# Twelve first projection tiles run in quarters of the contraction between the adaLN tiles

## What was changed

Three j of u, b, c and zb, twelve tiles, are no longer run as whole tiles. They are run as twelve "parts": part p holds quarter p // 3 of the contraction of the four tiles of j = p % 3, and fills one ring slot of 1 MB by one DMA. The parts stand between the adaLN tiles (PARTS_AFTER: one after the adaLN tiles 11, 13, 15, 19, 21, 23 and 27, counted from 0, and five after 31). Their sums stay in banks 0 to 5 over the four quarters; adaLN tiles use banks 6 and 7 by turns. Of the adaLN tiles every fourth is plain, where every second was, and scale comes ahead of shift. While adaLN tiles and parts alternate, tiles are split one ahead instead of two. The sum of x's squares is 16 matmuls with `ones` on TensorE after the seventh adaLN tile, where it was one reduction on VectorE and one matmul. x is normalized in four quarters. The gate tiles of adaLN and the gate rows follow j = 3 and later.

```diff
-H_PARTS = [19, 21, 27]
-FIRST_ADA = [i for k in range(KT) for i in (k, KT + k)]
+FIRST_ADA = [i for k in range(KT) for i in (KT + k, k)]
+
+
+QUART = 4
+AHEAD = 3
+PARTS_AFTER = {11: [0], 13: [1], 15: [2], 19: [3], 21: [4], 23: [5], 27: [6], 31: [7, 8, 9, 10, 11]}
+PART_TAGS = ("u", "b", "c", "zb")
...
     for n, i in enumerate(FIRST_ADA):
-        add("ada", i, "ada", i, "plain" if n % 2 else "one")
-    for j in range(KT):
+        add("ada", i, "ada", i, "plain" if n % 4 == 3 else "one")
+        for p in PARTS_AFTER.get(n, []):
+            add("part", p, "in", IN1["u"] + p % AHEAD, "part")
+    for j in range(AHEAD, KT):
         for tag in ("u", "c", "b", "zb"):
             add(tag, j, "in", IN1[tag] + j, "full")
-        if j < KT - LATE_ADA:
-            add("ada", 32 + j, "ada", 32 + j, "summed")
+        if j - AHEAD < KT - LATE_ADA:
...
+FIRST = NO["u", AHEAD]
+LAST_PARTS = [NO["part", (QUART - 1) * AHEAD + j] for j in range(AHEAD)]
...
+EVACS = [0 if kind == "part" and n not in LAST_PARTS else len(PART_TAGS) if kind == "part" else 1
+         for n, (*_, kind) in enumerate(TILES)]
+EVAC_NO = [sum(EVACS[:n]) for n in range(NT + 1)]
...
+BANK = [6 + FOLD_NO[n] % 2 if n < FIRST else (7, 6)[n - FIRST] if n < FIRST + 2 else (n - FIRST - 2) % BANKS
+        for n in range(NT)]
...
+BANK_BEFORE = [None if TILES[n][4] == "part" else max((m for m in range(n) if BANK[n] in banks_of(m)), default=None)
+               for n in range(NT)]
...
-def tiles_to_split(first, n):
-
-    return range(first, min(n + HI, NT))
+def tiles_to_split(first, n, ahead):
+
+    return range(first, min(n + ahead, NT))
...
+                _, i, w, chunk, kind = TILES[n]
+                if kind == "part":
+                    ks = slice(i // AHEAD * QUART, (i // AHEAD + 1) * QUART)
+                    tiles = a["w_in"][IN1["u"]:IN1["ga"]].rearrange("(t j) p k c -> p t j k c", j=KT)
+                    sp.dma_start(raw[SLOT[n]].rearrange("p (t k) c -> p t k c", k=QUART),
+                                 tiles[:, :, i % AHEAD, ks, :]).then_inc(landed[SLOT[n]], 16)
+                else:
+                    sp.dma_start(raw[SLOT[n]], a["w_" + w][chunk]).then_inc(landed[SLOT[n]], 16)
...
-                if n >= BANKS:
-                    pe.wait_ge(tile_evac, n - BANKS + 1)
+                if BANK_BEFORE[n] is not None:
+                    evacuated(pe, BANK_BEFORE[n])
...
-            for t, i in enumerate(FIRST_ADA):
-                tile("ada", i, cact[:, :].unsqueeze(2) if PLAIN[NO["ada", i]] else cact_parts)
-                if t == 11:
-                    pe.wait_ge(summed, 1)
-                    mm(banks[4][:, 0:T], ones[:, :], start_sum, start=True, stop=True).then_inc(ss_ready, 1)
-            fold()
+            def part_tile(n):
+
+                s, f = SLOT[n], n % HI
+                q, j = divmod(TILES[n][1], AHEAD)
+                pe.wait_ge(split, SPLIT_NO[n] + 1)
+                pe.wait_ge(h_split, q + 1)
+                for t in range(len(PART_TAGS)):
+                    o = part_bank(j, t)
+                    for k in range(QUART * q, QUART * (q + 1)):
+                        wh, wl = (w[:, QUART * t + k % QUART, :] for w in (w_hi[f], w_lo[s]))
+                        mm(o, wh, h_hi[:, k, :], start=k == 0 and t % 2 == 0, stop=False, skip_group_check=True)
+                        mm(o, wh, h_lo[:, k, :], start=False, stop=False, skip_group_check=True)
+                        ins = mm(o, wl, h_hi[:, k, :], start=False, stop=k == KT - 1, skip_group_check=True)
+                    if t == 0:
+                        fold()
+                ins.then_inc(tile_done, 1)
+
+            for n in range(FIRST):
+                tag, i = TILES[n][:2]
+                if tag == "part":
+                    part_tile(n)
+                    continue
+                tile("ada", i, cact[:, :].unsqueeze(2) if PLAIN[n] else cact_parts)
+                if i == FIRST_ADA[6]:
+                    for k in range(KT):
+                        if k % 8 == 0:
+                            pe.wait_ge(squares, k // 8 + 1)
+                        ins = mm(banks[4][:, 0:T], ones[:, :], x_squares[:, k, :], start=k == 0, stop=k == KT - 1)
+                    ins.then_inc(ss_ready, 1)
 
 
             h = (h_hi, h_lo)
-            for j in range(KT):
+            for j in range(AHEAD, KT):
                 for tag in ("u", "c", "b", "zb"):
-                    tile(tag, j, h, ahead=(h_split, 4) if j == 0 and tag == "u" else None)
-                    if j == 1 and tag == "u":
+                    tile(tag, j, h)
+                    if j == AHEAD + 1 and tag == "u":
                         second_rows(1)
-                if j < KT - LATE_ADA:
-                    summed_tile(NO["ada", 32 + j])
-                if j == 0:
+                if j - AHEAD < KT - LATE_ADA:
+                    summed_tile(NO["ada", 32 + j - AHEAD])
...
-            for t, i in enumerate(FIRST_ADA):
-                ada(i)
+            def take_part(n):
+
+                j = TILES[n][1] % AHEAD
+                act.wait_ge(tile_done, n + 1)
+                for tag, dst, func in CONV:
+                    if j and tag == "u":
+                        act.wait_ge(conv_mixed, j)
+                    if j and tag == "b":
+                        act.wait_ge(conv_done, j)
+                    fn(dst, part_bank(j, PART_TAGS.index(tag)), func, bias=col(tag, j)).then_inc(tile_evac, 1)
+
+            CONV = (("u", cu_, ACT.Identity), ("c", cc_, ACT.Identity), ("b", cb_, ACT.Identity), ("zb", cz_, ACT.Silu))
+            for n in range(FIRST):
+                tag, i = TILES[n][:2]
+                t = FOLD_NO[n]
+                if tag == "part":
+                    prepare(n, 2 if n < LAST_PARTS[0] else HI)
+                    finish(n - 1)
+                    if i == PARTS_AFTER[31][0]:
+                        first_h(3)
+                    if EVACS[n]:
+                        take_part(n)
+                    continue
+                if t % 8 == 1 and t > 8:
+                    first_h(t // 8 - 1)
+                prepare(n, 2)
+                if n:
+                    finish(n - 1)
+                take_rows("ada", i, 1 if PLAIN[n] else 2)
                 if t == 2:
                     link(fn(lbc[:, 0:2, :], cols("lb", 16).rearrange("p (l h) -> p l h", l=2), ACT.Exp))
                     act.wait_ge(params_in, 16 * N_PARAMS)
                     fn(wg_hi[:, :, :], wg, ACT.Copy).then_inc(wg_rounded, 1)
-                if 4 <= t < 8:
+                if 3 <= t < 5:
                     act.wait_ge(x_in, 16)
-                    part = slice(4 * t - 16, 4 * t - 12)
+                    part = slice(8 * t - 24, 8 * t - 16)
                     fn(x_squares[:, part, :], x_first[:, part, :], ACT.Square).then_inc(squares, 1)
-                if t == 12:
+                if t == 7:
                     act.wait_ge(ss_ready, 1)
                     fn(start_rms, banks[4][:, 0:T], ACT.Sqrt, bias=eps_col[:, :], scale=1.0 / D).then_inc(rms_ready, 1)
-                if t in H_PARTS:
...
-            for t, i in enumerate(FIRST_ADA):
-                prepare(NO["ada", i])
-                if t + 1 in H_PARTS:
-                    scales(H_PARTS.index(t + 1))
-                if t - 2 in H_PARTS:
-                    rest_of_h(H_PARTS.index(t - 2))
+            def normalize(q):
+
+                part = slice(4 * q, 4 * q + 4)
+                v.tensor_tensor(x_first[:, part, :], x_first[:, part, :], b3(start_rms, 4), ALU.mult).then_inc(xr_ready, 1)
+
+            for n in range(LAST_PARTS[0]):
+                tag, i = TILES[n][:2]
+                t = FOLD_NO[n]
+                prepare(n, 2)
+                if tag == "part":
+                    if i == PARTS_AFTER[31][0]:
+                        scales(3)
+                    elif i == PARTS_AFTER[31][1]:
+                        rest_of_h(3)
+                    continue
+                if t % 8 == 0 and t:
+                    scales(t // 8 - 1)
+                if t % 8 == 1 and t > 8:
+                    rest_of_h(t // 8 - 1)
                 if t == 3:
                     dve.wait_ge(par_in, 16)
                     dve.wait_ge(act_step, 1)
@@ -1337,14 +1434,10 @@
                     dve.wait_ge(wg_rounded, 1)
                     v.tensor_tensor(wg_lo[:, :, :], wg, wg_hi[:, :, :].bitcast(F32), ALU.subtract).then_inc(wg_split, 1)
                 if t == 8:
-                    dve.wait_ge(squares, 4)
-                    v.tensor_reduce(start_sum, x_squares.rearrange("p k t -> p t k"), AX.X, ALU.add).then_inc(summed, 1)
-                if t == 14:
                     dve.wait_ge(rms_ready, 1)
                     link(v.reciprocal(start_rms, start_rms))
-                    v.tensor_tensor(x_first, x_first, b3(start_rms, KT), ALU.mult).then_inc(xr_ready, 1)
-            scales(3)
-            rest_of_h(3)
...
```

(154 more changed lines are left out.)

## The program it belongs to

```python
c_act = jax.nn.silu(c)
mod = c_act @ w_ada[l] + b_ada[l]                 # 2048 -> 3 x 2048 (adaLN)
shift, scale, gate = jnp.split(mod, 3, axis=-1)
h = rms_norm(x, norm1_w[l]) * (1.0 + scale[:, None, :]) + shift[:, None, :]
proj = h @ w_in[l] + b_in[l]                      # 256 tokens, contraction of 2048
(q, k, v, o, z_a, i_pre, f_pre, u, b_gate, c_gate, z_b, g_a, g_b) = jnp.split(proj, split_points, axis=-1)
h_b = b_gate * causal_depthwise_conv(c_gate * u, conv_w[l])
y_b = (h_b * jax.nn.silu(z_b)) @ w_proj_b[l]
...
```

## Where the time went without the edit

| | |
|---|---|
| median of 3 runs | 2124.2 us (2123.56 to 2124.61) |
| profiled execution | 2120.39 us, span 2118.7 us on the slowest core |
| spans of the 8 cores | 2107.9 to 2118.7 us |
| PE busy | 1830.6 us, 86% |
| DVE busy | 1333.2 us, 63% |
| ACT busy | 919.1 us, 43% |
| HBM read | 434.07 MB, 205 GB/s over the span |

### One profiled run, no edit

How to read it: one execution, slowest core, us unless ns; L and a number is a source line. 1 busy time by engine, 2 the same in 40 slices (tenths; PEclk the granted TensorE clock), 3 DMA queues, 4 the chain that set the end, 5 groups by cost and what they waited for, 6 DMA issues and landing times.

```text
span 2118.7 us, 35576 instructions; the slowest of 8 cores (2107.9 to 2118.7 us)
## 1 busy us (share of the span) xinstructions
PE 1830.6 (86%) x15804; PEld 1776.1 (84%) x15804; DVE 1333.2 (63%) x1351; ACT 919.1 (43%) x1109; POOL 123.0 (6%) x113
## 2 busy tenths in 40 slices
PE   6999999999999999999999999979999979883001
PEld 5789999999999999999999999978998868772000
DVE  3667878855444455555557675567565576756977
ACT  4543443444333445555554334545656563631000
POOL 3000000000000000000000000000000000014830
PEclk9999999999999999999999999989999988886555
DMA  9965666655545544444444656534345365789997
GB/s 305 308 235 197 221 236 219 219 207 185 185 179 179 179 160 161 169 168 160 166 173 175 223 206 233 187 114 140 140 145 172 113 205 199 236 291 330 343 337 242
DMA packets 60458, 436.65 MB, mean 206 GB/s; under 512 B 6896, under 2 KB 7536, under 8 KB 7664
## 3 DMA queue, kind: packets, MB, share of 16 engines
q1 hardware_dynamic: 50208, 364.53, 49.6%
q0 software_dynamic: 9216, 67.11, 9.3%
q10 hardware_dynamic: 880, 2.71, 0.4%
HBM read 434.07 MB, written 0.26 MB: 205 GB/s over the span
## 4 chain that ended last, share of the span: by engine, by line
PE 75%; DMA 8%; DVE 8%; ACT 4%; POOL 3%; issue 2%; SPq 0%; DVEq 0%; POOLq 0%; ACTq 0%
PE bank L486 21%; PE bank L488 20%; PE bank L487 20%; DMA arena<-in_peer_v,arena 5%; PE bank L483 2%; POOL arena L1913 2%; DVE w_lo L1282 2%; PE bank L493 2%; DMA arena<-in_w_ada 2%; ACT w_hi L858 2%; PE bank L492 1%; PE bank L747 1%; DMA arena<-in_w_query 1%; PE bank L757 1%; DMA arena<-in_w_in 1%
## 5 line engine op out<-in xcount | busy, mean ns | idle before, releaser
L1282 DVE TENSOR_TENSOR w_lo<-arena,w_hi 128x2048 fp32r<-128x2048 f32 x304 | 694.4, 2291 | 473.3 <-ACT w_hi L858 469.8
L486 PE MATMUL bank<-h_hi,w_hi 128*128 128x256 f32 x3008 | 866.4, 288 | 19.7 <-DVE w_lo L1282 9.8
L487 PE MATMUL bank<-h_lo,w_hi 128*128 128x256 f32 x3008 | 855.1, 284 | 0.0
L488 PE MATMUL bank<-h_hi,w_lo 128*128 128x256 f32 x3008 | 855.1, 284 | 0.0
L486 PEld LDWEIGHTS bank<-h_hi,w_hi 128*128 128x128 f32 x3008 | 581.3, 193 | 27.1 <-issue 18.4
L858 ACT ACTIVATE w_hi<-arena 128x2048 fp32r<-128x2048 f32 x304 | 579.7, 1907 | 37.3 <-DMA arena<-in_w_ada 24.4
L487 PEld LDWEIGHTS bank<-h_lo,w_hi 128*128 128x128 f32 x3008 | 581.6, 193 | 0.3
L488 PEld LDWEIGHTS bank<-h_hi,w_lo 128*128 128x128 f32 x3008 | 580.9, 193 | 0.0
L867 ACT ACTIVATE arena<-bank,par 128x256 f32<-128x256 f32 x144 | 68.5, 475 | 396.7 <-PE bank L488 396.5
L834 PE MATMUL bank<-arena,same_token 128*32 128x512 f32 x8 | 5.8, 898 | 175.4 <-DVE arena L1824 175.4
L834 PEld LDWEIGHTS bank<-arena,same_token 128*32 128x32 f32 x8 | 1.2, 159 | 179.6 <-issue 178.3
(11 more groups left out here) (364 smaller groups left out, 2270.2 us busy)
## 6 DMA issues: line engine op xcount, KB each, us to landing
arena<-in_w_in SPq DMA_DIRECT2D x216, 1024.0 KB, 5.2
arena<-in_w_ada SPq DMA_DIRECT2D x48, 1024.0 KB, 8.4
arena<-in_w_out SPq DMA_DIRECT2D x32, 1024.0 KB, 6.6
arena<-in_w_pb SPq DMA_DIRECT2D x16, 1024.0 KB, 5.0
arena<-in_w_pa SPq DMA_DIRECT2D x16, 1024.0 KB, 5.6
arena<-in_w_query SPq DMA_DIRECT2D x16, 1024.0 KB, 17.4
arena<-in_x ACTq DMA_DIRECT2D x1, 2048.0 KB, 17.1
arena<-in_x SPq DMA_DIRECT2D x1, 2048.0 KB, 14.9
```

The costliest lines, as they stand in the source:

```text
L486: mm(bank[:, 0:T], wh, hi[:, k, :], start=first, stop=False)
L487: mm(bank[:, 0:T], wh, lo[:, k, :], start=False, stop=False)
L488: ins = mm(bank[:, 0:T], wl, hi[:, k, :], start=False, stop=last)
L1282: v.tensor_tensor(w_lo[s][:, :, :], raw[s], w_hi[m % HI][:, :, :].bitcast(F32), ALU.subtract).then_inc(split, 1)
```

## Forecast, written ahead of the run

TensorE was taken as the bound, later stages passing a shift on one to one: parts start at 80 us, plus 124 work and 14 waits, end at 218 against 204, taken as 12 us late; 2136 us, range 2112 to 2150.

## On the chip

Slower: a run takes 2.7% more time than it did.

The changed kernel is slower: 2179.9 and 2183.2 us in two runs, against a median of 2124.4 us in four runs of the kernel before (2123.6 to 2125.5). The ratio is 1.0268, 95% interval 1.0246 to 1.029, or 57 us. Two more of its runs (2342.9 and 2352.7 us) are left out of that, because the cores of one die ran at a granted clock of 0.77 to 0.79 in them.

What follows compares the result with a forecast made beforehand.

Steps and rivals of the forecast that it cites:

- 124 us of TensorE's work: Adaptive-norm tiles and parts from the first part on: 69 us of parts, 15 split tiles at 2.4, 5 plain at 3.9.
- 14 us of waits: TensorE's waits after the first part, for splits and h_hi: 10 to 18 us in all, taken as 14.
- the 12 us forecast: Predicted loss of the kernel: the twelve tiles' work ends 14 us late, taken as 12 for idle time that overlaps.
- The sum: End of the twelve tiles' work after the change: 80 + 124 + 14 = 218 us, against 204 before.
- The waits behind a split: Each pair of adaLN tiles waits about 2 us for a split: 4.1 us of preparation behind 2.4 of work.
- the late start: First part near 80 us, not 60: square sum 7 us, then a chain with about 8 us idle, twice.
- The other side: Faster kernel: root's chain hidden under DMA-bound tiles, parts from 62 us, stalls 8 us, end 194, kernel 2114; chance 0.28.
- 204 us in the sum: End of the twelve first tiles before the change: 135.5 + 12 x 5.7 us, gate rows left aside.

## Afterwards

### Why the prediction was right on the direction and wrong on the size

It forecast 2136 us (2112 to 2150), slower with a chance of 0.60. The kernel is slower, by 57 us and not by 12.

**The main cause is the loads of the parts together with splitting one tile ahead: 38 of the 57 us.** Each part gathers 512 pieces of 2 KB, every fourth 2 KB of four tiles that lie 16 MB apart in HBM. The 16 DMA engines need 3.78 us a MB over the first 260 us of the changed kernel; with each part laid out as one block of 1 MB it is 3.08, and the kernel takes 1.0182 times the time before instead of 1.0268. Splitting two tiles ahead on top brings 1.0087. Two ahead without the blocks brings nothing (1.0288, within its interval of the change): the earlier rounding only waits for loads, 74.4 us in all instead of 21.6. So the slow loads hide what the split costs, and either cure alone leaves 39 us or more of the loss.

**Where the prediction failed: it gave the parts no wait for their loads, too little for the splits, and TensorE's work at the full clock.** It let the parts start at 80 us and gave them 124 us of TensorE's work and 14 us of waits, so they were to end at 218. In the changed kernel they start at 89.4 us, TensorE is busy for 140.5 us and idle for 32.8, and they end at 262.6. The end is 45 us late, which is what lies between the 12 us forecast and the 57 measured: 9 in the start, 16 in the work, 19 in the waits. With the loads laid out as blocks they start at 86.7 us, with 133.8 us of work and 19.1 of waits, and end at 239.6. The kernel then still takes 2159.5 us, above the range, so the loads alone don't explain the miss.

**The parts' loads were priced at nothing.** The sum has no wait for a part's landing and gives no reason for that. A part is as many bytes as any tile, but in another order, and the diff showed that: four tiles, four steps of each. In the changed kernel a part's load is in flight for 19 us (97.87 to 116.53 us), and the part's first matmul stands 4.3 us behind its landing. The parts' packets of 2 KB took 214 ns each there, 6.9 us of the 16 engines for a part; as neighbours in HBM they took 113 ns, 3.6 us. The Trainium skill, page "DMA: Bandwidth & Descriptors", section "Latency and other measured facts", reports copies that slow down where the rows of a tile in HBM lie a large power of two apart (207 GB/s at 512 KiB, 164 at 2 MiB, 103 at 4 and 8 MiB, 214 at 4 MiB with 4 KiB of padding), and advises to pad the pitch or to lay tiles out contiguously. The second cure holds here: contiguous blocks of the same bytes, even in packets of 2 KB, brought 3.24 us a MB in place of 3.78. The page's case is not quite this one, as here the distances are 8 KB within a tile and 16 MB between tiles, and no run tells which of them matters.

**The waits behind a split were right in kind, short in size.** The prediction saw that with one tile of lead, 4.1 us of preparation stands behind 2.4 us of TensorE work, and gave all waits of this kind and for h_hi 10 to 18 us. With the loads cured they are 19.1 us in the parts' stretch, and 10.8 with two tiles of lead. Going from one to two ahead is worth 20 us (1.0182 to 1.0087): the parts start 6.8 us earlier, and their stretch is 8.3 us shorter in waits and 2.3 in work.

**TensorE's work was taken at the full clock.** The prediction read a split adaLN tile at 2.1 us (2.4 with its fold) from a stretch with a granted clock of 1.00. In the changed kernel four stretches of 25 us between 50 and 200 us have 0.74 to 0.86, and such a tile takes 84.34 - 80.77 = 3.6 us. With blocks, one ahead and eight added matmuls before each split adaLN tile and each of the first seven parts, TensorE had few gaps and a granted clock of 1.00 over the stretch of the parts, and its own work there took 122.6 us (164.9 busy, less 42.3 of added matmuls), close to the 124 of the sum. Without them the same work took 133.8 us at 0.93 with blocks, and 140.5 at 0.87 in the changed kernel. So the gaps came with slower work as well as with waiting. The added matmuls themselves cost more than they saved (1.0267 against 1.0182), so what the slower work costs the kernel is not isolated.

**Its account of the late start was right in kind, 9 us short.** It placed the first part near 80 us, behind the sum of squares (7 us), root, reciprocal, product and h_hi, with tiles split one ahead. The 16 matmuls take the 7.1 us that it estimated, but the start is at 89.4 us: a split adaLN tile of 3.6 us and, behind its end, the rounding and w_lo of the part stand right before it. The 79.9 us of the kernel with blocks and two ahead agree with the forecast by luck, since that is another kernel; with blocks and one ahead it is 86.7. With the normalization left out of the kernel with blocks and two ahead, the first part starts at 66.6 us and the kernel takes 1.002 times the time before instead of 1.0087, 14 us less.

**The other side was priced too well.** The forecast of a faster kernel, parts from 62 us and 8 us of stalls, would have ended the parts at 194 us. Even with fast loads, two ahead and no normalization at all they run from 66.6 to 208.5 us, and the kernel takes 1.002 times the time before (0.9986 to 1.0054). They start 4.6 us late, and need 141.9 us where 132 were forecast: 132.1 of work, at a granted clock of 0.95, and 9.8 idle. There was little idle time to fill in any case, as TensorE was busy for 24 of each 25 us between 75 and 125 us before the change.

**A row was misread, to little effect.** The prediction took 135.5 us for the start of the first tile that multiplies h. The kernel before runs 12 of that tile's 16 steps from 128.8 us on, and 135.46 is its last quarter:

```profile
L486 PE MATMUL bank<-h_hi,w_hi x12: 280/283/386, 128.8 to 132.8; 128*128 128x256 f32 x12
```

The 192 steps of the twelve tiles end at 211.5 us there, with about 6 us of gate rows among them, so near 206 without, against 204 in the sum.

What was isolated, in this order: loads 18 us, one ahead 20, the normalization 14, and 4 left, which its interval doesn't tell from nothing; 57 before rounding. The shares of the first two hold in this order only, and the third is the price of the whole normalization, which the kernel before pays in part as well.

### What to carry to other kernels

A load that gathers pieces of several tiles is not the load of a tile: price it from a row with the same pattern, and if there is none, treat it as unknown. Here laying the gathered bytes out as one block took a third of the loss away with nothing else changed. When two waits stand in one chain, curing the later one alone can show nothing, as here, so a run with both cures is needed before either is called harmless. A tile's time read at the full clock (2.1 us here) need not hold in a stretch with gaps (3.6 us).

### What the runs showed of the hardware

- Packets of 2 KB taken out of every 8 KB of four tiles 16 MB apart took 214 ns each, and 113 ns as neighbours in HBM; packets of 8 KB took 397 ns (means of the slowest core of each run). Over all loads of the first 260 us that is 3.78, 3.24 and 3.08 us a MB of 16 engines' time.
- In the profiled execution of the changed kernel the packets of 2 KB took 173 to 187 ns on cores 0, 2, 4 and 6 and 208 to 217 ns on cores 1, 3, 5 and 7, whose spans are 2154.8 to 2163.8 and 2172.0 to 2178.2 us. As neighbours in HBM they took 100 to 113 ns on all eight.
- The adaLN tiles, unchanged themselves but in one queue with the slow loads, landed 12.2 us after issue in place of 7.5.
- The granted clock of TensorE was 0.80 in a stretch where it was busy 20.7 of 25 us in short pieces, and 1.00 in the same stretch where added matmuls kept it busy for 23.9. The busy time alone doesn't tell the clock: from 150 to 175 us of the changed kernel it was busy 20.6 of 25 us at 1.00.
- The same 1259 matmul records of the parts' stretch took 122.6 us of TensorE's busy time at a granted clock of 1.00, 133.8 at 0.93 and 140.5 at 0.87.
